# Residual and squares of the last group in two parts, with the 12 rows' sums in a bank of their own

### What is the reference?

```python
def conv_ffn(h, conv_prev, w_up, conv_w, conv_b, w_down):
    u, conv_new = causal_dwconv(h @ w_up, conv_prev, conv_w)
    gate, val = jnp.split(u + conv_b, 2, axis=-1)
    return (jax.nn.silu(gate) * val) @ w_down, conv_new      # w_down: 2816 x 1024
...
f, f_conv_new = conv_ffn(rmsnorm(x, norm_ffn[l]), f_conv, w_up[l], ...)
x = x + f
y = x * lax.rsqrt(jnp.mean(x * x, axis=-1, keepdims=True) + 1e-6) * norm_final
```

### What was edited?

In the last group (`G_DOWN + 1`) alone, the 12 rows' products go to bank 2 instead of the group's own, with a start flag of their own. The last product of the 64 rows raises a new signal `top_pe`. VectorE's residual is done in two instructions: columns 0 to 255 upon that signal, columns 256 to 383 when the slot counter says that the last `rest` is done; each has its signal. ScalarE squares each part upon its own signal, and TensorE's two summing products wait for one part each, in place of both for the last.

```diff
--- before.py
+++ after.py
@@ -590,6 +590,9 @@
 
             return by_rows(ap)[:, r::2, 0:TOP] if r < 2 else by_rows(ap)[:, :, TOP:WP]
 
+        def rest_bank(g):
+            return bank(2 if g == G_DOWN + 1 else BANK[g])
+
         def turn_bank(g):
 
             return bank(TURN_BANK[g])
@@ -680,8 +683,9 @@
         rows_act = Steps(sem("rows_act"), [(g, ["rows"]) for g in range(len(OUTS)) if OUTS[g][0] in turned_kinds])
         turn_pe = Steps(sem("turn_pe"), [(g, ["t"]) for g in range(len(OUTS)) if OUTS[g][0] in turned_kinds])
 
-        res_dve = Steps(sem("res_dve"), [(s, ["add0", "add1"]) for s in (1, 2, 3)])
-        res_act = Steps(sem("res_act"), [(1, ["sq1"]), (2, ["sq1"]), (3, ["sq0", "sq1"])])
+        res_dve = Steps(sem("res_dve"), [(s, ["add0", "top1", "add1"][::2 if s < 3 else 1]) for s in (1, 2, 3)])
+        res_act = Steps(sem("res_act"), [(1, ["sq1"]), (2, ["sq1"]), (3, ["sq0", "top1", "sq1"])])
+        top_pe = Steps(sem("top_pe"), [(3, ["top1"])])
         xt_pe = Steps(sem("xt_pe"), [(s, ["t0", "t1"]) for s in (1, 2)])
         xt_dve = Steps(sem("xt_dve"), [(s, ["xw0", "xw1"]) for s in (1, 2)])
         rstd_pe = Steps(sem("rstd_pe"), [(s, ["sum"]) for s in (1, 2, 3)])
@@ -887,7 +891,9 @@
                 elif kind in LATE:
                     x_, w = operand(kind, kk), by_k(buffer(n), kind)[:, k, :]
                     for h in range(2):
-                        mm(bank(BANK[g])[TOP * h:TOP * h + TOP, 0:PACK_A], x_[:, 0:TOP], w[:, PACK_A * h:PACK_A * h + PACK_A], begins, ends)
+                        q = mm(bank(BANK[g])[TOP * h:TOP * h + TOP, 0:PACK_A], x_[:, 0:TOP], w[:, PACK_A * h:PACK_A * h + PACK_A], begins, ends)
+                    if g == G_DOWN + 1 and ends:
+                        q.then_inc(*top_pe.did(3, "top1"))
                     return
                 else:
                     q = mm(bank(BANK[g])[0:ROWS_OF[kind], 0:COLS[kind]], operand(kind, kk), by_k(buffer(n), kind)[:, k, :], begins, ends)
@@ -902,8 +908,9 @@
                         kk = K_OF[kind] * (MO_ORDER[n - FIRST_SLOT[g]] if kind == "w_out" else n - FIRST_SLOT[g]) + k
                         x_, w = operand(kind, kk), by_k(buffer(n), kind)[:, k, :]
                         for j in range(B32):
-                            q = mm(bank(BANK[g])[q32(j), PART[1]], x_[:, TOP:WP], w[:, P * j:P * j + P], False,
-                                   n == LAST_SLOT[g] and k == K_OF[kind] - 1, within=True)
+                            alone = g == G_DOWN + 1
+                            q = mm(rest_bank(g)[q32(j), PART[1]], x_[:, TOP:WP], w[:, P * j:P * j + P], alone and n == FIRST_SLOT[g] and k == 0,
+                                   n == LAST_SLOT[g] and k == K_OF[kind] - 1, within=not alone)
                     q.then_inc(slot_done, 1)
 
             def freed(g, b):
@@ -961,8 +968,11 @@
 
             def squares(s, b, start):
 
-                pe.wait_ge(*res_act.at(s, f"sq{b}"))
+                if (s, b) != (3, 1):
+                    pe.wait_ge(*res_act.at(s, f"sq{b}"))
                 for x, same in enumerate((same64, same32)):
+                    if (s, b) == (3, 1):
+                        pe.wait_ge(*res_act.at(3, ("top1", "sq1")[x]))
                     q = mm(pm[:, 1, PACK + x:PACK + x + 1], same[:], ssq[:, s, b, x:x + 1], start and (x == 0 or s < 3), b == 1, within=s == 3 and x > 0)
                 return q
 
@@ -1408,9 +1418,15 @@
             def res(s, b):
 
                 g = {1: G_WOUT, 2: G_WO, 3: G_DOWN}[s] + b
+                o = x_pk[:, b, :]
+                if (s, b) == (3, 1):
+                    v.wait_ge(*top_pe.at(3, "top1"))
+                    v.tensor_tensor(o[:, PART[0]], bank(BANK[g])[:, PART[0]], o[:, PART[0]], ALU.add).then_inc(*res_dve.did(3, "top1"))
+                    v.wait_ge(slot_done, LAST_SLOT[g] + 1)
+                    v.tensor_tensor(o[:, PART[1]], rest_bank(g)[:, PART[1]], o[:, PART[1]], ALU.add).then_inc(*res_dve.did(3, "add1"))
+                    return
                 v.wait_ge(slot_done, LAST_SLOT[g] + 1)
                 v.wait_ge(own_loaded, 16 * 2)
-                o = x_pk[:, b, :]
                 v.tensor_tensor(o, bank(BANK[g])[:, 0:PACK], o, ALU.add).then_inc(*res_dve.did(s, f"add{b}"))
 
             def xt(s, b):
@@ -1898,6 +1914,12 @@
                     act.wait_ge(*post_dve.at(g, "gate2"))
                     f(ug[:, i % 2], ug[:, i % 2], ACT.Silu).then_inc(*post_act.did(g, "silu"))
             def res(s, b):
+                if (s, b) == (3, 1):
+                    act.wait_ge(*res_dve.at(3, "top1"))
+                    f(yrow[:, 1, PART[0]], x_pk[:, 1, PART[0]], ACT.Square, accum_out=ssq[:, 3, 1, 0:1]).then_inc(*res_act.did(3, "top1"))
+                    act.wait_ge(*res_dve.at(3, "add1"))
+                    f(yrow[:, 1, PART[1]], x_pk[:, 1, PART[1]], ACT.Square, accum_out=ssq[:, 3, 1, 1:2]).then_inc(*res_act.did(3, "sq1"))
+                    return
                 act.wait_ge(*res_dve.at(s, f"add{b}"))
                 if s == 1:
                     act.wait_ge(*mo_act.at(0, "st"))
```

### Where does the old version spend its time?

One profiled execution on the slowest core, in us unless ns is written; L12 is line 12 of the kernel. 1 busy time (PEld: TensorE's weight loads), 2 busy tenths in 40 slices (PEclk: granted clock), 3 DMA queues, 4 the chain that ended last, 5 costly groups with the idle time before them and its releaser, 6 DMA issues.

```text
span 410.7 us, 10818 instructions; the slowest of 8 cores (406.5 to 410.7 us)
## 1 busy us (share of the span) xinstructions
PE 381.1 (93%) x4578; PEld 281.2 (68%) x4578; DVE 210.8 (51%) x537; ACT 176.5 (43%) x362; POOL 131.8 (32%) x152
## 2 busy tenths in 40 slices
PE   1999999989988899999899989999999999999994
PEld 1957687768864567666688778676766677677663
DVE  0197889975888428756375321212321665566101
ACT  2573687688682752384824444052113110111011
POOL 1065567885431340018565967100000000000000
PEclk9999999999999999999999999999999999999998
DMA  7987622105001332359441999799999999999201
GB/s 200 300 274 224 238 96 101 53 9 168 32 2 61 101 106 103 104 162 334 172 153 51 306 332 346 233 328 303 329 342 333 318 310 343 337 327 315 108 3 38
DMA packets 23995, 82.08 MB, mean 200 GB/s; under 512 B 3270, under 2 KB 4326, under 8 KB 23820
## 3 DMA queue, kind: packets, MB, share of 16 engines
q1 hardware_dynamic: 22950, 78.56, 58.7%
q0 software_dynamic: 784, 2.82, 1.8%
q10 hardware_dynamic: 214, 0.03, 0.0%
HBM read 78.50 MB, written 2.89 MB: 198 GB/s over the span
## 4 chain that ended last, share of the span: by engine, by line
PE 73%; DVE 12%; POOL 5%; ACT 3%; issue 3%; DMA 2%; ACTq 0%; SPq 0%; DVEq 0%; POOLq 0%
PE pg L829 57%; PE pm L829 11%; DMA t_kvT<-in_x_dram 2%; POOL t_WL L2211 2%; PE pg L938 2%; POOL t_lev L2222 1%; DVE t_XL L1298 1%; PE pm L1121 1%; DVE pg L1346 1%; ACT t_tmp L1805 1%; DVE t_past L1285 1%; DVE t_hE L1715 1%; DVE t_hE L1716 1%; DVE t_past L1287 1%; POOL t_lev L2267 1%
## 5 line engine op out<-in xcount | busy, mean ns | idle before, releaser
L2211 POOL TENSOR_TENSOR t_WL<-t_raw,t_WH 128x512 fp32r<-128x512 f32 (+1 forms) x30 | 55.3, 1859 | 42.3 <-ACT t_WH L1805 42.0
L829 PE MATMUL pg<-t_more_raw,t_xw 128*32 128x128 f32 (+1 forms) x1056 | 62.2, 311 | 0.0
L829 PEld LDWEIGHTS pg<-t_more_raw,t_xw 128*32 128x32 f32 (+1 forms) x1056 | 42.4, 119 | 15.8 <-issue 5.2
L829 PE MATMUL pg<-t_XH,t_WH 128*128 128x512 f32 (+1 forms) x120 | 49.5, 413 | 2.3 <-POOL t_WL L2211 1.4
L829 PE MATMUL pg<-t_WH,t_XH 128*128 128x512 f32 x128 | 45.1, 412 | 4.3 <-DVE t_Kn L1315 1.9
L829 PE MATMUL pg<-t_XL,t_WH 128*128 128x512 f32 (+1 forms) x120 | 46.8, 390 | 0.0
L829 PE MATMUL pg<-t_XH,t_WL 128*128 128x512 f32 x112 | 43.7, 390 | 0.0
L2372 POOL TENSOR_TENSOR t_yrow<-t_x_pk,t_w_final 128x384 f32<-128x384 f32 x1 | 1.0, 1000 | 130.6 <-ACT t_yrow L1805 130.6
L1805 ACT ACT_TABLE_LOAD x27 | 34.6, 1283 | 1.7 <-PEq L2499 1.3
L829 PEld LDWEIGHTS pg<-t_WH,t_XH 128*128 128x128 f32 x128 | 24.0, 188 | 11.2 <-issue 4.8
L829 PEld LDWEIGHTS pg<-t_XH,t_WH 128*128 128x128 f32 (+1 forms) x120 | 21.8, 182 | 10.5 <-DVE t_XL L1298 2.9
(11 more groups left out here) (326 smaller groups left out, 693.9 us busy)
## 6 DMA issues: line engine op xcount, KB each, us to landing
t_more_raw<-in_weights_dram SPq DMA_DIRECT2D x86, 512.0 KB, 15.0
t_raw<-in_weights_dram SPq DMA_DIRECT2D x48, 512.0 KB, 4.7
t_kvT<-in_x_dram SPq DMA_DIRECT2D x4, 512.0 KB, 9.7
t_tmp<-in_mem_prompt_dram SPq DMA_DIRECT2D x1, 1024.0 KB, 10.1
t_memT<-in_mem_cols_dram SPq DMA_DIRECT2D x1, 1024.0 KB, 12.2
t_Kn<-in_cache_mem_k_dram SPq DMA_DIRECT2D x1, 1024.0 KB, 6.0
t_Vn<-in_cache_mem_v_dram SPq DMA_DIRECT2D x1, 1024.0 KB, 6.5
out_dram<-t_Kn POOLq DMA_DIRECT2D x1, 1024.0 KB, 12.6
```

The source lines that it names most:

```text
L829: return pe.matmul(out, lhsT, rhs, start=start, stop=stop, skip_group_check=within)
L2211: q = pool.tensor_tensor(low_of(n)[:, m], buffer(n)[:, m], high_of(n)[:, m].bitcast(F32), ALU.subtract)
```

### How long did it take before?

| | |
|---|---|
| time, median of three runs | 412.02 us (411.74 to 412.14) |
| the profiled execution's own time | 412.77 us |
| span of its slowest core (core 2 of 8) | 410.7 us |
| spans of the cores | 406.5 to 410.7 us |
| granted TensorE clock, mean of core 2 | 0.995 |
| busy: PE, DVE, ACT, POOL | 381.1, 210.8, 176.5, 131.8 us |
| share of the chain that ended last: PE, DVE, ACT | 73%, 12%, 3% |

### Did it help?

Run time stayed within half a per cent, down by 0.28%.

| | before | changed |
|---|---|---|
| time, median of 17 runs each | 411.55 us | 410.49 us |
| ratio, with 95% interval | | 0.9972 (0.9959 to 0.9986) |
| span of the slowest core in the profiled execution | 410.7 us | 406.7 us |
| from the first matmul of the last four blocks to the first store's issue | 6.78 us | 5.89 us |

What follows compares the result with a forecast made beforehand. The prediction took one chain behind the last weight passes to set the end; residual 0.28, squares 0.41 and sums 0.25 us give 0.94 us, and 412.02 less 0.94 is 411.08, forecast as 411.1 us, between 410.7 and 411.7.

Steps and rivals of the forecast that it cites:

- the 0.2% that the prediction took as its bound: Whole kernel time: bound of 0.2%, or 0.82 us; chances 0.6 for faster, 0.36 no difference, 0.04 slower.
- the end is one chain behind the last product: Behind the last weight passes: last pass, residual, squares, sum over partitions, root, reciprocal, last product, store set the end.
- the 64 rows' part would be done before the pass ends: Under the 12 rows' pass: residual (0.42 us) and square with sum read (0.6 us) end near 404.0 us.
- Residual: VectorE behind the last pass: shrinks from 384 to 128 columns, 0.56 to about 0.28 us, taking off 0.28 us.
- Squares: ScalarE behind the last pass: the first activation leaves the chain, taking off 0.41 us.
- Sums: TensorE's sums over partitions: half of their 0.61 us runs ahead, taking off about 0.25 us.
- the changed operations on the pass cost nothing: At the chain's end: second operations keep their latency; added signals and waits (0.04 us each between engines) lie beside it.
- The strongest case against: Tail: split's fixed costs, useless waiting product, pass slowed half a microsecond; gains cancel, 412.3 us; no-difference chance 0.36.

### Why was the prediction right in the mechanism and missed the time?

The main cause, shown: the residual and the square of the 64 rows now run while TensorE still makes the 12 rows' last products ("the pass", 1.5 us), their partition sum runs behind the pass while VectorE is still on the 12 rows, and the chain behind the pass is 0.89 us shorter on every core (from the last four blocks' first matmul to the store's issue 5.89 us in place of 6.78). 0.89 of 411.55 us is 0.22%, inside the measured 0.14% to 0.41%. With the bank and the split kept but the early start undone the same stretch took 6.84 us. The time as a whole fell by 0.28%; the interval leaves out a ratio of 1, but it holds gains on both sides of the 0.2% that the prediction took as its bound.

- That the end is one chain behind the last product, with nothing else waiting: right. It holds on all eight cores within 0.02 us.
- That the 64 rows' part would be done before the pass ends: right. It was expected to end about 1.15 us after the pass's first weight load and came 1.09 us after it (399.90 to 400.99 us on core 2), 0.43 us before the pass ended.
- Residual, forecast 0.28 us: 0.27 us, by the early residual alone (6.51 us in place of 6.78). The price of 128 columns, read from another VectorE operation with two widths (485 and 346 ns), carried over: 384, 256 and 128 columns took 0.56, 0.42 and 0.29 us.
- Squares, forecast 0.41 us: 0.40 us. The second square took 0.31 us standing alone against 0.29 us behind another one.
- Sums, forecast 0.25 us: 0.22 us. Two matmul records take 0.38 us and four 0.61, so half of the work is more than half of the time. The prediction called 0.25 us "half of the sums' 0.61 us", which is 0.31; it gave no reason for the smaller figure, and even that was too much by 0.03 us, the largest miss of a term.
- That the changed operations on the pass cost nothing: right. The last four blocks' products and the pass together took 3.40 us, against 3.39 before.
- The strongest case against, that fixed costs, the waiting product and the flags would eat the gain: it did not come. The split's fixed cost is 0.07 us (two residuals back to back took 0.63 us, one 0.56); it showed in the stretch when nothing ran early (6.84 or 6.85 us in place of 6.78), while in the changed kernel the residual gave its full 0.27 us. The early product did save its 0.22 us (without it 6.11 us).
- The time: forecast 411.1 us with a range of 410.7 to 411.7, measured 410.49, below the range. The step that failed is the one from gain to time. The gain of 0.94 us was taken off the median of three runs, 412.02 us; they lay within 0.4 us of each other and looked like a firm base, and the range added nothing for it. Over 17 runs the same kernel's median was 411.55 us and the runs compared ranged from 410.1 to 412.7. So the base was 0.47 us high, more than the whole distance from the forecast to the lower bound; even the gain exactly as the tail has it, 411.55 less 0.89, gives 410.66 us, below 410.7. The remaining 0.12 us (1.06 us between the medians against the forecast 0.94) is well inside the ratio's interval, which is about 0.55 us to either side.
- Where that spread comes from lies ahead of the change: on the eight cores of one execution the last four blocks start between 396.9 and 401.0 us, and the tail behind is constant. The slowest of eight such cores sets the time. The traces show most of that scatter near the start of the kernel: between the earliest and the latest of these cores the first products on the normalized input are already 4.21 us apart, behind input loads that landed at different times (rows in the last section). What delays a load is not shown. A gain beyond the tail is not shown: over all cores and the timed runs on one chip the mean span fell by 0.96 us with a standard error of 0.10, and 0.89 of it is the tail.

The bank is the part that is easily taken for bookkeeping. With the 12 rows' sums back in the group's own bank, and the pass held until VectorE had read the 64 rows' columns, the stretch took 6.49 us, so 0.60 of the 0.89 us hang on the bank. The Trainium skill, "PSUM — Partial Sum Buffer", section "PSUM bank collisions raise a hardware error", says that two engines that use one bank and the same 32 partitions at once collide, whether or not the columns are the same, and it asks for signals by bank and quadrant of 32 partitions, not by address. The 64 rows' sums and the 12 rows' both lie on all 128 partitions here, so no quadrant separates them. By that rule the alternative to an own bank is to take turns; no run here shows a collision, but the price of turns is the measured 0.60 us.

### What carries over to other kernels?

When the last accumulation is made of parts with different consumers, let the larger part end first, give it a signal and the later part its own PSUM bank; then residual and squares of the first part cost nothing while they are shorter than the pass behind, as here 1.09 us under 1.5 us. Price such a change link by link from the chain of waits: here the change came within 0.05 us of its sum, and four variants, priced from the traces of both kernels, within 0.02. For the time itself, a median of three runs is a base only within the spread of the slowest core, here some 0.5 us, and the range must carry that besides the error of the gain.

### What was not expected of the hardware?

- The cores run the same program to within 0.02 us from the last four blocks to the store, but come to that point up to 4.1 us apart (396.90 and 400.96 us in one execution, cores 1 and 2). Their mean granted clocks are 0.992 and 0.995, the higher on the later core, so the clock does not account for it.
- One product into a single column (two matmul records) took 0.38 us from its start to its end, two such products (four records) 0.61 us. The second adds 0.23 us, about what its weight loads add (0.52 us for four, 0.30 us for two).

Most of the 4.1 us opens in the first 21 us. These are rows of the kernel before, core 1 and then core 2: ScalarE's square over the second piece of the input that it takes, and TensorE's first product on the normalized input.

```profile
7.03 1.06 ACT L1805 ACTIVATE t_tmp<-t_kvT 128x1024 f32<-128x1024 f32 x1 [0.51 <-DMA t_kvT<-in_x_dram]
16.59 0.40 PE L829 MATMUL pg<-t_XH,t_WH 128*16 128x512 f32 x1
```

```profile
10.73 1.06 ACT L1805 ACTIVATE t_tmp<-t_kvT 128x1024 f32<-128x1024 f32 x1 [3.06 <-DMA t_kvT<-in_x_dram]
20.80 0.40 PE L829 MATMUL pg<-t_XH,t_WH 128*16 128x512 f32 x1
```

The load of that piece is what both wait for, and it lets core 2 begin 3.70 us later. From the first such product to the last four blocks the eight cores then took 380.0 to 382.4 us, so a smaller part of the scatter arises on the way.
